# Pool rows from transposed u, constants in two transfers, and a new order of small blocks, head changes and end

## The edit

The output rows of u are no longer projected a second time: ScalarE keeps a contiguous copy of the sample columns of u (`u_s`), and `pe_utok` transposes that and the last 15 prompt columns, in f32. For groups 1 to 3 this stands after the first za unit of the group before. The constants come in two transfers, the masks in the later one; x tile 1 is loaded ahead of them, and the weights of u ahead of those of the gates and of q. ScalarE does one small activation before its first tile. In the load, TensorE does the block-4 units of u ahead of tiles 2 and 3. In the heads, 128-column units stand beside 512-column units in one step instead of together at the head change. Around the end of the heads `nout`, the rest of the first output unit, its addition and the loads of x move; in the tail VectorE normalises tile 15 before it adds tile 16.

```diff
-C_CM = 128 ... C_MM = 528 ...
+C_MM = 128 ... C_SM = 178
+C_CM = 182 ... C_BDT = 454

 def units_u(g):
-    return [...] + [("utok", g)]
+    return [...]

 def units_c(g):
-    return [(x, 2 * g + ob, b) for ob in range(2) for b in BL for x in ("za", "mix")]
+    units = [(x, 2 * g + ob, b) for ob in range(2) for b in BL for x in ("za", "mix")]
+    return units[0:1] + [("utok", g + 1)] + units[1:] if g < 3 else units

 def head_units(h):
-    steps = [([], [o[0]])] + [([z[i]], [o[i + 1]]) for i in range(8)]
-    steps += [([z[8], o[9]], [z[9], ("k", r, 4), ("k", r + 1, 4)]), ([("q", r, 4), ("q", r + 1, 4)], [("q", r, 0)])]
-    big = [(x, r + dc, b) for b in range(3) for x in ("q", "k") for dc in range(2)][1:11]
+    k = [[("k", r + dc, b) for dc in range(2)] for b in BL]
+    q = [[("q", r + dc, b) for dc in range(2)] for b in BL]
+    steps = [([], [o[0]])] + [([z[i]], [o[i + 1]]) for i in range(7)]
+    steps += [([z[7]], [o[8], q[1][0]])]
     if h < 2:
-        return steps + [([big[2 * i]], [big[2 * i + 1]]) for i in range(5)]
+        steps += [([z[8], q[1][1]], [o[9]]), ([z[9], k[1][0]], [k[0][0]]), ([k[1][1]], [q[2][0]]), ([k[0][1], q[2][1]], [q[0][0]])]
+        return steps + [([k[2][0]], [k[2][1]]), ([q[0][1], q[3][0]], [q[3][1]]), ([k[3][0]], [])]
     v3 = [("v3", ct) for ct in range(18)]
-    steps += [([big[2 * i]], [big[2 * i + 1]] + v3[2 * i:2 * i + 2]) for i in range(3)]
-    return steps + [([big[6]], v3[6:11]), (v3[11:12], v3[12:18])]
+    steps += [([z[8], q[1][1]], [o[9], k[1][0]]), ([z[9], k[1][1]], [k[0][0], q[2][0]]), ([q[2][1]], [k[0][1]] + v3[0:3])]
+    return steps + [([q[0][0], k[2][0]], v3[3:6]), ([q[0][1], k[2][1]], v3[6:9]), ([], v3[9:13]), ([], v3[13:18])]

 def fill(h, t):
         if h == 3:
-            return [("k", 6, 2), ("k", 7, 2)], [("k", 6, 3), ("k", 7, 3)]
+            return [("k", 6, 2)], [("k", 7, 2), ("k", 6, 3), ("k", 7, 3)]
...
         if t == 2:
-            return [("q", 7, 3)], [("nout",)]
+            return [("q", 7, 3)], []
         if t == 3:
-            return [], [("out", 0, 0)]
+            return [("nout",)], [("out", 0, 0)]

 def sp_load(sp):
             load_x(sp, 0)
-            sp.dma_start(out=cst[:], in_=consts[:, :]).then_inc(*land("const"))
-            for i in range(1, 6):
+            load_x(sp, 1)
+            sp.dma_start(out=cst[:, 0:C_CM], in_=consts[:, 0:C_CM]).then_inc(*land("const"))
+            for i in range(2, 6):
                 load_x(sp, i)
+            sp.dma_start(out=cst[:, C_CM:C_N], in_=consts[:, C_CM:C_N]).then_inc(*land("masks"))

 def dve_load(dve):
             for i in range(18):
+                if i == 1:
+                    dve_xnT(dve, 1)
                 if i < 17:
                     dve_xb(dve, i + 1)
-                dve_xnT(dve, i)
+                if i != 1:
+                    dve_xnT(dve, i)

 def pe_utok(pe, g):
-            wt = wslot[W_SLOT[("u", g)]]
-            w_ready(pe, "u", g)
+            for ib in range(2):
+                for b in BL:
+                    pe.wait_ge(*is_free(("u", 2 * g + ib, b)))
             bank = pe_claim(pe, ("utok", g))
-            for k in range(8):
-                pe.matmul(out=ps[:, bank, 0:256], lhsT=xnT[:, k, CS:CS + 128], rhs=wt[:, k, :], ...)
-            for k in range(8):
-                ins = pe.matmul(out=ps[0:15, bank, 256:512], lhsT=xnT[:, k, TP - 15:TP], rhs=wt[:, k, :], ...)
+            for ib in range(2):
+                u = u_[ib]
+                pe.transpose(out=ps[:, bank, 128 * ib:128 * ib + 128], in_=u_s[ib][:], identity=identf)
+                ins = pe.transpose(out=ps[0:15, bank, 256 + 128 * ib:384 + 128 * ib], in_=u[:, UP0 + 1 + TP:UP0 + 16 + TP], identity=identf)

 def act_u(act, cb, b):
+                act.activation(out=u_s[cb % 2][:], in_=ps[:, bank, 16:144], func=AF.Copy)

 def tensor_program(pe):
-            pe_tile(pe, 2)
-            for b in BL:
+            for i, u in enumerate(units_load(4)):
+                pe_unit(pe, u)
+                if i == 1:
+                    pe_tile(pe, 2)
+                if i >= 1:
+                    pe_tile(pe, 2 + i)
+                    pe_gate(pe, 1 + i)
+            pe_tile(pe, 6)
+            pe_gate(pe, 5)
+            for b in BL[1:]:
...
-                if s == 55:
-                    pe_out_rest(pe)
                 for u in before:
                     pe_unit(pe, u)
                 ...                              # chunk's vk and S
+                if s == 55:
+                    pe_out_rest(pe)

 def scalar_program(act):
+            act.wait_ge(*due("dve_const", "half"))
+            act.activation(out=junk[:, 0:1], in_=mhalf[:], func=AF.Square).then_inc(*tick("act_first"))

 def vector_program(dve):
-                for use in fill_of(s - 1)[1] if s >= 1 else []:
+                for use in fill_of(s - 1)[1] if s >= 56 else []:
...
+                if s == 55:
+                    dve_out_add(dve, 0, 0)
...
             dve_out_add(dve, 14, 1)
+            dve_out_add(dve, 15, 0)
             dve_out_norm(dve, 13)
-            for j in (15, 16):
-                dve_out_add(dve, j, 0)
-                dve_out_add(dve, j, 1)
-                dve_out_norm(dve, j - 1)
+            dve_out_add(dve, 15, 1)
+            dve_out_norm(dve, 14)
+            dve_out_norm(dve, 15)
+            dve_out_add(dve, 16, 0)
+            dve_out_add(dve, 16, 1)

 def gpsimd_program(pool):
+            load_w(pool, "u", 0)
             pool.dma_start(out=wg[:], ...)
-            load_w(pool, "u", 0)
-            load_w(pool, "q", 0)
             for i in range(18):
                 pool_tile(pool, i)
+                if i == 1:
+                    load_w(pool, "q", 0)

 def sync_program(sp):                            # the same lines, moved ahead of the store of C of the step
+                if h == 3 and t == 2:
+                    sp.wait_ge(*due("pe_q", 7, 3))
+                    load_xo(sp, 0)
+                    load_xo(sp, 1)
```

More of the change, by code:

```diff
@@ L38 @@
 C_ID = 0
[L39 to L49, removed]
+C_MM = 128
+C_N1 = 130
+C_PS = 138
+C_MH = 146
+C_BB = 154
+C_M0 = 162
+C_SM = 178
+C_CM = 182
+C_BD = 310
+C_BDS = 438
+C_BDT = 454
 C_N = 582
@@ L134, in units_u @@
 def units_u(g):
-    return [x for ib in range(2) for x in [("sprev", 2 * g + ib)] + [("u", 2 * g + ib, b) for b in BL]] + [("utok", g)]
+    return [x for ib in range(2) for x in [("sprev", 2 * g + ib)] + [("u", 2 * g + ib, b) for b in BL]]
 def units_c(g):
-    return [(x, 2 * g + ob, b) for ob in range(2) for b in BL for x in ("za", "mix")]
+    units = [(x, 2 * g + ob, b) for ob in range(2) for b in BL for x in ("za", "mix")]
+    return units[0:1] + [("utok", g + 1)] + units[1:] if g < 3 else units
 def units_fm(kinds, hd):
@@ L351, in build_pass @@
         qi = sb("qi", [128, 1])
+        u_s = [sb(f"u_s{i}", [128, 128]) for i in range(2)]
         qtmp = sb("qtmp", [128, 16])
@@ L505, in act_tile @@
             act.wait_ge(*due(f"xt{i % 6}", i))
[L506 to L509, removed]
+            act.wait_ge(*due("act_sq", i - 1) if i > 0 else due("act_first"))
             act.activation(out=junk[0:n, :], in_=xt[i % 6][0:n, :], func=AF.Square, accum_out=ssq[0:n, i:i + 1]).then_inc(*tick("act_sq", i))
@@ L572, in dve_gates1 @@
             dve.wait_ge(*due("pe_gate"))
+            dve.wait_ge(*due("masks"))
             dve.scalar_tensor_tensor(out=g3(g_nf), in0=gcol(1), scalar=-1.0, in1=bb[:, 4:8].unsqueeze(1).to_broadcast([128, 18, 4]),
@@ L600, in pe_gates1 @@
             pe.wait_ge(*due("dve_gate", "ex"))
+            pe.wait_ge(*due("masks"))
             pe.matmul(out=ps[:, 5, 4:72], lhsT=cst[:, C_CM:C_CM + 128], rhs=g_sp[:, 4:72], start=True, stop=False)
@@ L707, in pe_utok @@
         def pe_utok(pe, g):
-            wt = wslot[W_SLOT[("u", g)]]
-            w_ready(pe, "u", g)
+            for ib in range(2):
+                for b in BL:
+                    pe.wait_ge(*is_free(("u", 2 * g + ib, b)))
             bank = pe_claim(pe, ("utok", g))
-            for k in range(8):
-                pe.matmul(out=ps[:, bank, 0:256], lhsT=xnT[:, k, CS:CS + 128], rhs=wt[:, k, :], start=(k == 0), stop=(k == 7))
-            for k in range(8):
-                ins = pe.matmul(out=ps[0:15, bank, 256:512], lhsT=xnT[:, k, TP - 15:TP], rhs=wt[:, k, :], start=(k == 0), stop=(k == 7))
+            for ib in range(2):
+                u = u_[ib]
+                pe.transpose(out=ps[:, bank, 128 * ib:128 * ib + 128], in_=u_s[ib][:], identity=identf)
+                ins = pe.transpose(out=ps[0:15, bank, 256 + 128 * ib:384 + 128 * ib], in_=u[:, UP0 + 1 + TP:UP0 + 16 + TP], identity=identf)
             ins.then_inc(*tick("pe_utok", g))
@@ L1001, in act_vk @@
             if ct == SC:
+                if h >= 1:
+                    act.wait_ge(*due("act_kwj", h - 1, NSEQ - 1))
                 act.activation(out=ktok[:, :], in_=psb(bank)[:, 512:768], func=AF.Copy).then_inc(*freed(("vk", h, ct)))
@@ L1692, in sync_program @@
```

## The computation

```python
xn = rms_norm(h, norm_w)                      # 1024 features
proj = xn @ w_in                              # u_a, z_a, q, k, v, o, z_b: 1024 each, and 8 gate columns
pooled, pool_rows = causal_multiscale_pool(u_a, pool_prev, pos0)   # windows 2, 4, 8, 16; pool_rows: last 15 rows of u
y_a = einsum(pooled, w_pool) * pool_scale * silu(z_a)
# 4 heads of 256, chunkwise mLSTM with stabilised gates ig, lf
state, ht = mlstm_run(q, k / 16, v, ig, lf)   # C: 256 x 256 and n: 256 per head and sequence
hn = layer_norm(ht) * mhln_w
y_b = hn * sigmoid(o) * silu(z_b)
out = rms_norm(h + concat(y_a, y_b) @ w_out, normf_w)
```

## Baseline

| what | value |
|---|---|
| time, median of 3 runs | 732.91 us (732.64 to 733.06) |
| profiled execution, its own time | 733.62 us |
| span of the profiled execution, slowest core (5) | 732.1 us |
| spans of the 8 cores | 727.3 to 732.1 us |
| TensorE (PE) busy | 685.0 us, 94% |
| VectorE (DVE) busy | 403.7 us, 55% |
| ScalarE (ACT) busy | 349.6 us, 48% |
| GpSimd (POOL) busy | 118.6 us, 16% |
| chain that ended last: PE | 86% |
| chain that ended last: issue, DVE, DMA, ACT | 4%, 3%, 3%, 2% |

### One profiled run, no edit

One profiled execution on the slowest core, in us unless ns is written; L12 is line 12 of the kernel. 1 busy time (PEld: TensorE's weight loads), 2 busy tenths in 40 slices (PEclk: granted clock), 3 DMA queues, 4 the chain that ended last, 5 costly groups with the idle time before them and its releaser, 6 DMA issues.

```text
span 732.1 us, 15925 instructions; the slowest of 8 cores (727.3 to 732.1 us)
## 1 busy us (share of the span) xinstructions
PE 685.0 (94%) x4545; PEld 397.7 (54%) x4545; DVE 403.7 (55%) x942; ACT 349.6 (48%) x752; POOL 118.6 (16%) x320
## 2 busy tenths in 40 slices
PE   1899999999999999899998999998998799999995
PEld 1655545545445566666666666666674345455542
DVE  2874727347273366555566654665335546666653
ACT  2753433323233566565666665665654534333421
POOL 2450000000000112111111211311112102111120
PEclk9999999999999999999999999999999999999999
DMA  8999121110232533262192632643525756555422
GB/s 204 311 199 154 30 45 30 14 32 15 60 73 53 113 95 88 67 166 85 51 194 91 144 95 67 139 123 87 134 70 123 181 177 202 187 185 179 167 94 110
DMA packets 50963, 84.83 MB, mean 116 GB/s; under 512 B 4126, under 2 KB 39074, under 8 KB 50866
## 3 DMA queue, kind: packets, MB, share of 16 engines
q1 hardware_dynamic: 45410, 64.41, 27.9%
q0 software_dynamic: 5472, 19.42, 16.4%
HBM read 75.83 MB, written 27.85 MB: 142 GB/s over the span
## 4 chain that ended last, share of the span: by engine, by line
PE 86%; issue 4%; DVE 3%; DMA 3%; ACT 2%; POOL 0%; SPq 0%; DVEq 0%; ACTq 0%; POOLq 0%
PE ps L683 46%; PE ps L1273 16%; PE ps L984 5%; PE ps L965 2%; DMA yT<-xp 2%; PE ps L1115 2%; PE ps L703 2%; PE ps L1107 2%; PE ps L1154 2%; PE ps L1158 2%; PE ps L1222 1%; PE ps L1105 1%; DMA xnT<-xp 1%; PE ps L1016 1%; PE ps L988 1%
## 5 line engine op out<-in xcount | busy, mean ns | idle before, releaser
L683 PE MATMUL ps<-xnT,wslot 128*128 128x512 bf16 (+2 forms) x1920 | 385.6, 350 | 8.1 <-ACT reg_t L831 3.7
L683 PEld LDWEIGHTS ps<-xnT,wslot 128*128 128x128 bf16 x1920 | 170.5, 99 | 165.2 <-issue 10.8
L1273 PE MATMUL ps<-wslot,yT 128*128 128x512 bf16 x556 | 124.2, 382 | 1.0 <-DVE xnT L1303 1.0
L1198 POOL TENSOR_TENSOR stt<-stt,mhalf 128x1 f32<-128x1 f32 x68 | 37.4, 549 | 354.1 <-DVE stt L1191 354.1
L1180 DVE BATCH_NORM_STATS2 stt<-ps 128x6 f32<-128x256 f32 x68 | 29.2, 429 | 107.6 <-PE ps L1107 107.6
L1273 PEld LDWEIGHTS ps<-wslot,yT 128*128 128x128 bf16 x556 | 53.6, 98 | 64.0 <-issue 3.1
L898 DVE SCALAR_TENSOR_TENSOR yT<-ps,cst,yT 128x512 bf16<-128x512 f32 (+1 forms) x40 | 26.5, 670 | 61.7 <-ACT yT L808 59.9
L1006 ACT ACTIVATE reg_a<-ps,EX 128x256 bf16<-128x256 bf16 (+1 forms) x68 | 32.5, 478 | 57.6 <-PE ps L988 57.6
L984 PE MATMUL ps<-wslot,xnT 128*128 128x256 bf16 (+1 forms) x432 | 56.0, 273 | 0.7
L1303 DVE TENSOR_TENSOR xnT<-ps,xnT 128x512 f32<-128x512 f32 x34 | 23.3, 688 | 49.5 <-PE ps L1273 46.6
L984 PEld LDWEIGHTS ps<-wslot,xnT 128*128 128x128 bf16 (+1 forms) x432 | 41.4, 97 | 16.0 <-issue 1.7
(11 more groups left out here) (177 smaller groups left out, 847.7 us busy)
## 6 DMA issues: line engine op xcount, KB each, us to landing
reg_a<-sC SPq DMA_DIRECT2D x64, 256.0 KB, 3.4
C_sample<-reg_a SPq DMA_DIRECT2D x64, 256.0 KB, 2.4
wslot<-wi POOLq DMA_DIRECT2D x28, 512.0 KB, 7.4
yT<-xp SPq DMA_DIRECT2D x16, 512.0 KB, 7.8
xnT<-xp SPq DMA_DIRECT2D x16, 512.0 KB, 4.7
y_prompt<-xnT SPq DMA_DIRECT2D x16, 512.0 KB, 2.9
wslot<-wo POOLq DMA_DIRECT2D x8, 512.0 KB, 7.7
C_prompt<-reg_a SPq DMA_DIRECT2D x4, 256.0 KB, 3.4
```

What stands on the lines that cost most here:

```text
L683: ins = pe.matmul(out=ps[:, bank, 0:n], lhsT=wt[:, k, f0:f0 + 128], rhs=xnT[:, k, c0:c0 + n], start=(k == 0), stop=(k == 7))
L1198: pool.tensor_tensor(out=s[:, 11:12], in0=s[:, 10:11], in1=mhalf[:, :], op=ALU.pow).then_inc(*tick("pool_pow", i))
L1273: ins = pe.matmul(out=ps[:, bank, :], lhsT=yT[:, ic, c0:c0 + 128], rhs=wt[:, o0:o0 + 512], start=(ic == 0), stop=(ic == 15))
```

## A guess before measuring

TensorE, busy 94% of the span with 86% of the chain of waits, was taken to set the end. Gains of 4, 8 and 2.5 us sum to 14.5, less 2.5 for new waits leaves 12: 721 us, between 714 and 727.

## Timing with the edit

Change in run time: +0.61%.

The changed kernel takes 738.04 us (median of 4 runs, 737.2 to 738.15) beside 732.98 us of the kernel before: a ratio of 1.0061 with a 95% interval of 1.0043 to 1.0079. It is slower by some 5 us, where 12 us less were forecast.

A forecast was written before the change was run, and what follows sets the result against it.

The forecast's parts named there:

- the 8 us of the heads and their end: Three head changes and first output unit: spreading small blocks and moving the addition recovers about half of 17 us, 8 us.
- 17 us with the clock: TensorE idle of 2.4, 2.6, 2.6 and 5.0 us at head changes and first output unit, plus clock falls of 1.7 + 1.6 + 1.4.
- new waits in the whole kernel: Whole kernel: 2.5 us taken back from the summed gains for waits that the new order makes.
- The head changes: Three changes between heads: TensorE idles 2.4, 2.6 and 2.6 us, to be partly recovered by spreading small blocks.
- The load: Between 18 and 28 us: fewer bytes ahead of first x tiles and u's small units ahead of tile 2 give about 2.5 us.
- The rows of u: Second projection of u rows replaced by 16 f32 transposes: about 5.4 us go, less 0.5 us per moved unit, net 4 us.
- The strongest way to the other side: Mid-head: new waits on evictions open six more gaps of 4 us with clock falls, ending about 743 us; slower had chance 0.03.
- The tail: End of the kernel: gives next to nothing, since the last addition still follows the last matmul.

## Review

### Why the prediction was wrong

**The main cause.** The change puts VectorE's addition of the first half of output tile 0 at the end of its step instead of the start. There it stands behind work that needs TensorE's matmuls of the same step, while TensorE, done with those, waits for the PSUM bank that the addition empties: 2.5 to 3.2 us of idle TensorE on all eight cores. With this addition alone put back, the changed kernel takes 0.9982 of the time of the kernel before instead of 1.0061, and its median span falls from 735.0 to 730.6 us, by 4.4 of the 6.3 us that the change had added to it; with this move alone made in the kernel before, that one takes 1.0047. (The old place had a price too: in the kernel before the addition waited there 1.1 to 2.9 us for its tile of x on seven cores, which the change's earlier loads of x do away with.) Of the 4.4 us, the way from the first half to the next output matmul gives 2.5 (4.8 to 2.3) and the 14 output tiles behind it 1.6 (127.0 to 125.4). The latter is the clock: on seven of the eight cores TensorE runs at the lower of its two levels (1.2 instead of 2.4 GHz) for 2.7 us or more behind the gap, and matmuls that start 0.22 us apart at full clock start 0.43 us apart. On the one core where it does not, the 14 tiles took 125.4 us; where a 3.4 us fall reached into them, 126.6 to 127.0. The Trainium skill (TensorE: Matmul & The Clock Gate, HAM oscillation) describes such falls for bursts of matmuls that are parted by longer waits for transfers, of 3 to 5 us. Here the waits ahead of the tiles were 2.5 to 3.2 us, and the clock was down behind them: on the slowest core 32 output matmuls took 8.75 us behind the gap and 7.07 later.

**The step that failed first: the 8 us of the heads and their end.** The prediction added up the idle time in four stretches, three head changes and the end of the heads, 17 us with the clock, and took half of it as gained, since the small blocks were spread and the addition and the rest of the output unit were moved. For new waits in the whole kernel it took back 2.5 us. What it did not do is follow where each moved piece stands in the order of its own engine. For the addition one look at the VectorE program shows it behind operations that need matmuls of the same step. Measured, in place of 8 us gained: the heads are 2.0 us longer (334.1 instead of 332.1), and the way from the last projection through the first output tile and the 14 tiles behind it is 4.7 us longer.

**The head changes.** That spreading the small blocks closes the gaps there was right as far as it went: idle time in the three stretches fell from 2.4, 2.6 and 2.6 us to 1.1, 1.1 and 1.8, and the clock no longer falls in the heads on any core. But the heads in all went from 332.1 to 334.1 us, and with the old order put back into the changed kernel to 331.5. The gaps moved: TensorE's waits in the heads come to 16.0 us, with the old order to 11.8. The largest new part is the chunk's numerator, which waits for ScalarE's copy of v: 8 times with 5.5 us in place of 3 with 2.1. In each of the first two heads it waits four times, in the three steps that have only a 128-column unit between the chunk's transposes and its numerator (0.5 to 0.6 us each) and in the one that has none (1.04 us). On cores where the clock did not fall the old order took 330.7 to 331.0 us, so the new one costs some 3.3 us by its waits; each fall of the clock that it spares gives 1.3 back. The kernel before has none to two such falls in the heads, by core (330.9 to 333.4 us), so that its slowest core lost only 0.8 us by the new order where the median lost 2.0: the prediction's 17 us with the clock were read on that slowest core.

**The load: 2.5 us forecast as gained, 2.1 us lost.** The prediction counted on fewer bytes ahead of the first x tiles and on u's small units ahead of tile 2. Some of it came: u's first small unit ran at 15.0 us instead of 17.9, and the fourth x tile landed earlier (15.3 instead of 17.6 us on core 0). But the constants, which hold the identity that the transposes need, landed later although their transfer had shrunk from 291 to 91 KB. Issues of the changed kernel's first 12 us on core 5, with KB each and us to landing:

```profile
wslot<-wi POOLq DMA_DIRECT2D x2, 512.0 KB, 10.1
yT<-xs SPq DMA_DIRECT2D x1, 512.0 KB, 4.6
...
cst<-consts SPq DMA_DIRECT2D x1, 91.0 KB, 9.0
```

And of the first 8 us of the kernel before, on the same core:

```profile
cst<-consts SPq DMA_DIRECT2D x1, 291.0 KB, 4.7
```

In the kernel before the constants took 4.7 us, issued ahead of u's weights; now those weights are issued 0.4 us ahead of them, and so is x tile 1. The identity is cast at 11.1 us instead of 6.8 (medians), with the transfers put back at 6.9. Of the two, x tile 1 had landed by 4.9 to 6.1 us, but the first of u's weights only at 10.6 to 11.4, and the constants 0.2 us behind them on all eight cores; so it is the weights that they came behind, though that was not tried apart. The Trainium skill (DMA: Bandwidth & Descriptors, Issuing engines are not separate DMA queues) says that transfers from all issuing engines run on the same 16 DMA engines and interleave; the trace agrees in so far as the constants, on another queue, were held up beside those weights. With the DMA engines 0.99 busy between 18 and 28 us as before, the tiles from the fifth on came no earlier, so u's units, done early, left TensorE with less to do while it waited for them: 5.0 us idle of 10 instead of 2.7. On the slowest core its granted clock was at the lower level when the first 512-column unit began (0.50), and that unit took 3.2 to 4.5 us on seven cores, where before it took 1.89 on six and 2.5 on two. Undoing the transfers alone or the engines' order alone brought the end of the load from 56.1 to 54.6 and 54.5 us, and more cores to 1.89 or 2.5 us for that unit (all eight and five), so that most of the loss needs both halves. Its size is uncertain: with the same load three other runs ended it at 55.2 to 55.9 us.

**The rows of u: 4 us forecast, 2.5 us measured.** The prediction took 8.3 us for the second projection, 2.9 us for 16 transposes in its place (0.72 for four), and 0.5 us for each of three new waits. This was right in kind. The two projections of one group took about 1.94 us; the four transposes that replace them start 0.11 us apart, 0.44 us in all. The waits for the last eviction of u came as forecast, 0.5 us for each of the three moved units (1.5 us together). What was missed is the first group: it shortened the way to the gates by 1.3 us, but the way through the gates, a chain over VectorE and ScalarE, grew by the same 1.3 us (13.5 to 14.8), so that nothing of it was left.

**The strongest way to the other side** was named in the prediction as new waits on evictions in mid-head, each with a fall of the clock, priced as six gaps of 4 us, and slower was given a chance of 3 in 100. It came only in part: the new waits in the heads did open gaps, but of at most 1.1 us, and without a fall of the clock. The gap with a fall behind it came elsewhere, at the first output tile and by the order on VectorE, which the prediction had counted as a gain. One such gap, the small ones and the load were enough. The tail gave next to nothing, as forecast (21.7 to 21.5 us).

**What stays open.** The first output half ends 1.4 us later after the last projection than before (11.2 instead of 9.8). With the loads of x put back alone it came 10.9 us after it on all eight cores, so these cost nothing on some cores and up to 2 us on the worst. The other 1.1 us are the same on every core, and the trace has them as waits of TensorE: 3.7 us in that stretch where there were 2.6, a new one of 1.14 us for ScalarE's copy of the state among them. Which of the moves there (the n output, the rest of the first half) makes them was not tried apart.

### What to carry to other kernels

When an instruction moves within an in-order program, list what stands ahead of it on its own engine and what those wait for; if one of them waits for the engine that waits for the moved one, a short operation can become a gap of a whole chain. Idle time in a window is not a stock that a new order can draw on: cut the span at instructions that both orders have and compare the stretches, since here gaps that vanished in one window came back in steps that were full before. And filling TensorE early in a load bound by transfers can cost more than it saves, if it is then idle, and its clock low, when the large work begins.

### What the runs showed of the hardware

- A 91 KB transfer took 9.0 us to land with 512 KB of weights issued 0.4 us ahead of it on another queue, where 291 KB had taken 4.7 us, issued ahead of those weights (core 5).
- f32 transposes, of 128 and of 15 columns in turn, start 0.11 us apart in a row of four, although each shows a mean of 0.27 to 0.28 us in the rows.
- At the first output tile the clock was down on seven of eight cores behind a gap of 2.5 to 3.2 us, on some of them already from the waits ahead of it (on the slowest core 2.10 and 1.04 us). A fall of 3.4 us that reached into the 14 output tiles made them 1.3 to 1.7 us longer.
